# Four neighbouring partitions side by side in HBM for the weight stream of an encoder block on eight cores

**Profiler page.** How to read it: one execution, slowest core, us unless ns; L and a number is a source line. 1 busy time by engine, 2 the same in 40 slices (tenths; PEclk the granted TensorE clock), 3 DMA queues, 4 the chain that set the end, 5 groups by cost and what they waited for, 6 DMA issues and landing times.

```text
span 954.0 us, 7573 instructions; the slowest of 8 cores (950.9 to 954.0 us)
## 1 busy us (share of the span) xinstructions
PE 631.2 (66%) x3204; PEld 250.6 (26%) x3204; DVE 284.4 (30%) x393; ACT 108.3 (11%) x195; POOL 60.0 (6%) x63
## 2 busy tenths in 40 slices
PE   3475578878887788789889798765676424223345
PEld 0030123324333333233333263321233100000013
DVE  1012032354344315441441120000202464444333
ACT  0110110001110010001022232100212100000001
POOL 2000000000000000000000000000002222222210
PEclk8596698999898999999889997676668655555556
DMA  9999999999999999999999999999999999999995
GB/s 289 345 341 338 342 340 342 344 346 342 345 341 338 344 341 348 346 342 348 346 348 344 345 345 340 347 343 343 345 347 343 345 344 342 347 344 347 344 341 182
DMA packets 22876, 322.78 MB, mean 338 GB/s; under 512 B 2549, under 2 KB 2678, under 8 KB 3002
## 3 DMA queue, kind: packets, MB, share of 16 engines
q1 hardware_dynamic: 17002, 242.61, 73.7%
q0 software_dynamic: 5840, 79.69, 24.0%
HBM read 322.03 MB, written 0.26 MB: 338 GB/s over the span
## 4 chain that ended last, share of the span: by engine, by line
DMA 73%; PE 20%; DVE 5%; issue 1%; ACT 0%; SPq 0%; POOL 0%; DVEq 0%; POOLq 0%
DMA ring<-stream_dram 54%; DMA ring<-uv_dram,eidx 18%; PE ps L753 8%; PE ps L767 4%; DVE acc L1181 2%; PE ps L1129 2%; DVE ring L1506 1%; PE ps L815 1%; DMA facts<-facts_dram 1%; PE ps L905 1%; PE ps L783 1%; PE ps L1060 1%; PE ps L958 0%; PE ps L917 0%; PE ps L851 0%
## 5 line engine op out<-in xcount | busy, mean ns | idle before, releaser
L753 PE MATMUL ps<-ring,hT 128*128 128x512 f32 x576 | 284.9, 651 | 68.8 <-DMA ring<-stream_dram 66.6
L753 PEld LDWEIGHTS ps<-ring,hT 128*128 128x128 f32 x576 | 116.0, 207 | 239.8 <-issue 146.9
L1181 DVE SCALAR_TENSOR_TENSOR acc<-ring,cs,acc 128x2048 f32<-128x2048 f32 x45 | 105.8, 2350 | 133.8 <-DMA ring<-stream_dram 130.9
L1129 PE MATMUL ps<-ring,fa 128*32 128x512 f32 x208 | 47.8, 1051 | 93.1 <-DVE fa L1497 93.1
L1506 DVE CUSTOM_DVE_ANT_0 ring<-ring,h2rep 128x2048 f32<-128x2048 f32 x26 | 59.5, 2291 | 91.5 <-DMA ring<-uv_dram,eidx 91.5
L815 PE MATMUL ps<-ring,csb 128*32 128x512 f32 x256 | 48.5, 896 | 46.6 <-DMA ring<-stream_dram 45.9
L767 PE MATMUL ps<-ring,hT 128*32 128x512 f32 x448 | 63.0, 653 | 10.9 <-DMA ring<-stream_dram 10.8
L492 POOL DMA_INDIRECT ring<-uv_dram,eidx x26 | 41.2, 1585 | 99.0 <-PE ps L1129 78.0
L1129 PEld LDWEIGHTS ps<-ring,fa 128*32 128x32 f32 x208 | 8.0, 160 | 129.2 <-DVE fa L1497 110.9
L783 PEld LDWEIGHTS ps<-consts,ps_sb 128*128 128x128 f32 x224 | 33.7, 227 | 25.4 <-issue 25.3
L767 PE MATMUL ps<-ring,yT 128*32 128x512 f32 x128 | 25.3, 933 | 20.7 <-DMA ring<-stream_dram 20.7
(11 more groups left out here) (274 smaller groups left out, 387.8 us busy)
## 6 DMA issues: line engine op xcount, KB each, us to landing
ring<-stream_dram SPq DMA_DIRECT2D x114, 2048.0 KB, 25.3
ring<-stream_dram POOLq DMA_DIRECT2D x3, 2048.0 KB, 24.7
ring<-w_gate_dram POOLq DMA_DIRECT2D x3, 1024.0 KB, 28.6
hT<-xT_dram SPq DMA_DIRECT2D x1, 2048.0 KB, 32.6
ring<-w_gate_dram POOLq DMA_DIRECT2D x1, 2048.0 KB, 25.3
keys<-keys_dram SPq DMA_DIRECT2D x1, 1024.0 KB
ring<-w_gate_dram POOLq DMA_DIRECT2D x1, 768.0 KB, 30.1
ring<-uv_dram,eidx POOLq DMA_INDIRECT x26, 27.5
```

Of the source, the lines that this page charges most:

```text
L753: mm = pe.matmul(ps[t][:, :], hT[:, 4 * j + k, P * t:P * t + P], ring[:, c % RING, k, :], start=(j == 0 and k == 0), stop=(j == 3 and k == 3))
L1129: mm = pe.matmul(ps[2][OWN * g:OWN * g + OWN, :], fa[:, (pair // GROUP) % 2, pair % GROUP, :], rows_of(pair, 1)[:, W * g:W * g + W], start ...
L1181: ins = dve.scalar_tensor_tensor(d, w, cs[:, k:k + 1], d, ALU.mult, ALU.add)
```

**Starting point.**

- median of the runs: 960.74 us
- time of the profiled execution: 955.77 us
- its span, slowest core: 954.0 us
- spans of the 8 cores: 950.9 to 954.0 us
- PE busy: 631.2 us (66%)
- DVE busy: 284.4 us (30%)
- bytes moved by DMA, one core: 322.78 MB, mean 338 GB/s
- DMA packets: 22876

**Reference program.**

```python
ada = silu(c) @ w_ada + b_ada                      # 2048 x 12288
h   = rmsnorm(x) * (1 + scale1) + shift1
parts = split(h @ w_in)                            # attention q|k|v, HGRN2 q|f|f|i|g, gate_A, gate_B
y = sigmoid(g_a) * (attention @ w_branch_attn) + sigmoid(g_b) * (hgrn2 @ w_branch_hgrn)
x = x + gate1 * (y @ w_out)
h2 = rmsnorm(x) * (1 + scale2) + shift2
qp = h2 @ peer_wq                                  # scores, top 16 of 128 x 128 experts for each head
x = x + gate2 * sum(gelu(h2 . u[e]) * g * v[e])    # 8 heads x 16 experts for each token
return rmsnorm(x)
```

**Patch.** In HBM, `stream` gets the shape (32, 117, 4, 4096): the rows of partitions 4g to 4g+3 for one place lie side by side. A load then reads 32 pieces of 64 KB, 7488 KB apart, in place of 128 pieces of 16 KB, 1872 KB apart. The same bytes go to the same partitions, and the order and number of the loads stay. The SBUF side is written as (128, 4096), as the shapes of the two sides are otherwise not alike. The gathers, `w_gate` and all compute instructions are as before.

```diff
@@ -52,6 +52,7 @@
+NEAR = 4
@@ -399,7 +400,7 @@
-            eng.dma_start(ring[:, c % RING:c % RING + PER, :, :], loads[n]).then_inc(S(done), 16)
+            eng.dma_start(ring[:, c % RING:c % RING + PER, :, :].rearrange("p c a b -> p (c a b)"), loads[n]).then_inc(S(done), 16)
@@ -1587,7 +1588,7 @@
         parts = [at[name][tuple(key)] for name, *key in place_order()]
-        streams[flip] = np.stack(parts, 1)
+        streams[flip] = np.stack(parts, 1).reshape(P // NEAR, NEAR, len(parts), -1).transpose(0, 2, 1, 3)
```

**Forecast.** The prediction took the transfers to bound the kernel nearly from end to end, with about 715 us of stream loads on the path. A gain of about 2 us gave 960.7 - 2 = 959 us, range 950 to 966.

**Outcome.** The kernel needs nearly the same time, 0.38% more.

| | before | after |
|---|---|---|
| median of 12 runs each | 961.66 us (959.90 to 963.49) | 964.80 us (964.12 to 969.83) |
| ratio, with its 95% interval | | 1.0038 (1.0024 to 1.0052) |
| profiled execution's own time | 955.77 us | 964.83 us |
| spans of the 8 cores | 950.9 to 954.0 us | 957.7 to 963.1 us |
| PE busy, slowest core | 631.2 us | 630.4 us |

The change makes the kernel a little slower: 0.38%, about 3.1 us. The two traces are therefore 9 us apart where the medians are 3 us apart, and the difference between them must not be read as the cost of the change. Where the 3.1 us come from is shown by the experiments; why the traces lie further apart is taken up near the end.

What follows compares the result with a forecast made beforehand.

Steps and rivals of the forecast that it cites:

- What bounds the kernel: Nearly end to end, transfers bound it; the stream's 117 loads take about 715 us, all on the path; compute has slack.
- the place of a 16 KB row hardly matters for the rate: Stream and gathers: 343 and 345 GB/s in different patterns look like a ceiling, though a small cost per jump could hide.
- I take it that a small part of that comes, about 2 us: Stream loads: of the 10 us less if 348 GB/s replaced 343, about 2 us is gained.
- slower by over 0.3%: Whole kernel: the outcome on the slower side, chance 0.20, beside 0.38 for faster and 0.42 for within 0.3%.
- the prediction's strongest way to the slower side: Stream loads: engines meet in the same memory parts, rate falls to 338 GB/s, stream 725 us, kernel about 971 us.
- The SBUF side should still be written in rows of 16 KB, so no cost is added there: SBUF side of the stream's loads: rows stay 16 KB, so the change adds no cost there.

**Why the prediction was wrong.**

**What bounds the kernel: right.** The transfers were named as the bound, with all of the stream on the path. With the change the DMA engines are again 90% busy or more in 39 of 40 slices, and PE's busy time is as before, 630.4 against 631.2 us. So the rate of the transfers decides.

**That the place of a 16 KB row hardly matters for the rate: right in size only.** The argument was that random gathers and the regular stream ran at the same rate, 345 and 343 GB/s, so that both stand at a ceiling. All placements tried here lie within 0.7% of one another (ratios to before of 0.9987 to 1.0055). But both patterns had far-apart rows, and their agreement says nothing of rows side by side.

**The step that failed: "I take it that a small part of that comes, about 2 us" less.** It assumed that each jump between runs of 16 KB costs a little, so that any longer run saves. The longer runs of this change, in which the rows of four neighbouring partitions follow one another, cost. The change took 3.1 us more, ratio 1.0038 (1.0024 to 1.0052), and on a second chip 1.0017 (1.0006 to 1.0028). Taking it to its end, with all 2 MB of a load in one run, made it 1.0055 (1.0035 to 1.0075). The forecast of 959 us missed the side, and slower by over 0.3%, as it came out, had been given a chance of 0.20; the range of 950 to 966 us held the 964.8 us. A gain of the size that was forecast did appear, but in another layout: with runs of 512 KB that hold the rows of partitions four apart, the kernel took 1.6 us less than before (954.67 against 956.24 us, ratio 0.9987, 0.9975 to 0.9999), which is only just clear of noise.

**The main cause is that the rows of four neighbouring partitions follow one another in HBM.** On one chip the kernel with the change took 957.80 us, and one with even longer runs in which other rows are neighbours 954.67 us. Length alone, the coarser pitch and the form of the load do not explain it:

- Runs of 512 KB, whose neighbours are partitions four apart, took 954.67 us where the change took 957.80 us on the same chip, and the kernel before 956.24 us. So runs eight times as long cost nothing when they hold other rows. (Each run is 512 KB where the change has 64 KB, and the rows of four neighbouring partitions then lie 58.5 MB apart.)
- There a 16 KB packet of the stream took 756.1 ns, and with the change 760.9 ns, 4.8 ns more, while the gathers' packets took 755.1 and 754.8 ns. The SyncE queue's 114 loads have 128 packets each, 912 for each of 16 engines if they are shared out evenly; by this estimate 912 x 4.8 ns is 4.4 us, against 3.1 us measured between the two kernels.
- The load with all rows side by side has no coarse pitch and the short issue, and is slower all the same. That removes the prediction's strongest way to the slower side, 32 pieces at a coarser pitch meeting in the same parts of the memory (971 us), as the explanation.
- In all four traces of kernels with such neighbours (runs of 64 KB twice, of 2 MB, and of 64 KB with padding between them) a packet of the stream took 5.6 to 8.8 ns longer than one of the gathers' queue in the same trace; in the four without them 1.0 to 3.1 ns.

What separates these neighbours from long runs in general is one layout, and it changed the length of the runs and the distance between neighbouring partitions' rows as well. That 512 KB is a lucky length, or 58.5 MB a lucky distance, is unlikely, with the cost there at 64 KB and at 2 MB, but no run excludes it.

Why such neighbours read slower is open: no run separates the memory from the engine that reads. The Trainium skill, "DMA: Bandwidth & Descriptors", section "The descriptor swizzle", says that a load of 128 partitions is dealt out to the engines in groups of four neighbouring partitions. By that, and if an engine takes its rows in their order, the change gives each engine runs that it reads from end to end, one 16 KB row behind the other, and the runs of 512 KB give it far-apart rows whose neighbours other engines read at that time. The measured times agree with that division, but no trace here shows which engine wrote which partition.

**"The SBUF side should still be written in rows of 16 KB, so no cost is added there": right for the packets, incomplete for the load.** Packets and bytes are equal, 17002 and 242.61 MB. That the source would now be described in three dimensions was missed, and the issue of a load went from 328 to 535 ns. This turned out to be free: with the rows at their old places and that form the kernel stands at 1.0009 (0.9993 to 1.0025), at most 0.25% slower. A load takes about 25 us from issue to landing, so others are in flight while one is issued.

**Why the two profiles are 9 us apart.** The two chips differ by more than the change costs. The kernel before took 962.39 us on one chip and 956.24 us on another. The gathers, which nothing moved, ran at 754.8 ns a packet in the profile of before and at 761.3 ns in that of after. The first fits the second chip and the latter the first, so most of the 9 us is very likely the chip; which chip each of these two profiles comes from is not recorded with them.

**What to carry to other kernels.**

Longer contiguous runs in HBM are no gain by themselves once rows are 16 KB and the engines are busy: of the longer runs tried here, those of 64 KB and 2 MB lost 0.2 to 0.55%, and those of 512 KB gained 0.13%. Which partitions' rows lie side by side counted for more than how long the runs are, though here it is a matter of half a per cent. When an effect is that small, look in the same trace for transfers that the change did not touch and compare against them, and compare kernels on one chip.

**What the runs showed of the hardware.**

- The same kernel took 962.39 us on one chip and 956.24 us on another, 0.6%; the gathers' 16 KB packets took 760 to 763 ns on the one and 755 ns on the other.
- A load whose source has a third dimension took 535 ns to issue from SyncE's queue, 328 ns with two. With several loads of 2 MB in flight this cost nothing that was measured (ratio 1.0009, 0.9993 to 1.0025).
- A lower TensorE clock cost next to nothing here. In the kernel with runs of 512 KB one die had a granted clock of 0.709 and the other 0.777, and their cores ended at 951.5 and 950.7 us (medians of the dies).
- With all cores running, a core's mean rate over 350 to 690 us was 339 to 346 GB/s, by kernel and chip. The Trainium skill, "HBM Reference", section "Specifications (TRN2)", states a share of about 358 GB/s for each core of a pair; the traces stay 3 to 5% below it in every layout.
